# One kernel for two model blocks: inputs laid out by the host, batched modulation, constant products around the norms, and S5's sums on TensorE

## The edit

1. **Inputs laid out by the host.** Every weight block, modulation piece and small table lies in DRAM as it will lie in SBUF: one row of up to 8 KB for each partition. Some forty small loads become single ones (`cols`, `s5_lam`, `s5_b`, `s5_c`, `s5_dq`, `ssm_small`, `positions`, `p`), and the transposes of x, of the column tables, of lambda, of C and of p on TensorE are gone, with their copies.
2. **Batched modulation.** `c_spread` holds silu(c) in one column among zeros, so eight pieces add into different rows of one PSUM tile. ScalarE copies once for eight pieces, and TensorE turns once for eight (`turned_rows`).
3. **Constant products around the norms.** Four, five and eight 128x256 products of constants are put ahead of the sums of norms 1, 5 and 7, and five behind the sums of norms 1 to 8.
4. **S5.** VectorE makes the four products of a part, TensorE adds them with the identity into PSUM (`add_turns`), VectorE scans out of PSUM, and rotates back into a scratch tile. ScalarE copies that into `states`. Gelu takes whole banks, and 16 full transposes (`turn_z`) replace the 64. Half of the tiles are turned ahead of the third output unit. Rows of the glu weights are permuted to match (`Z_ORDER`).

```diff
-            load_stacks(sp, (3,))
-            sp.dma_start(mixT[...].rearrange("p (t a) n -> p t (a n)", t=TT),
-                         dram["x"][0].rearrange("(t p) d -> p t d", p=P)).then_inc(x_here, 16)
+            sp.dma_start(cols[:, :, :], dram["cols"]).then_inc(cols_here, 16)
+            sp.dma_start(xT[:, :, :], dram["x"]).then_inc(x_here, 16)
...
-                sp.dma_start(ring[:, b % RING],
-                             dram[name][kb * KB * P:(kb + 1) * KB * P, nb * NB:(nb + 1) * NB]
-                             .rearrange("(k p) n -> p k n", p=P)).then_inc(w_here[b % RING], 16)
+                sp.dma_start(ring[:, b % RING].rearrange("p a b -> p (a b)"), dram["blocks"][laid_out[b]])\
+                    .then_inc(w_here[b % RING], 16)
...
             def modulation_row(n):
-                act.wait_ge(ada_parts, n - PIECES + 1)
-                if n < ADA_PIECES:
-                    ins = nc.scalar.activation(ada_rows[:, n % KB], SPARE[:, 0:NB], ACT.Copy)
-                if n > PIECES:
-                    ins = nc.scalar.activation(mods[:, 2 * n - 2:2 * n], SPARE[:, NB:NB + 2], ACT.Copy)
-                ins.then_inc(ada_copied, 1)
+                if n % PIECES == 0 and n > PIECES:
+                    act.wait_ge(ada_parts, n - PIECES + 1)
+                    nc.scalar.activation(mods[:, 2 * n - 2 * PIECES:2 * n], SPARE[:, NB:NB + 2 * PIECES], ACT.Copy)\
+                        .then_inc(ada_copied, 1)
+                if n % PIECES == PIECES - 1:
+                    act.wait_ge(ada_parts, n - PIECES + 1)
+                    nc.scalar.activation(ada_rows[:, 0], SPARE[:, 0:NB], ACT.Copy).then_inc(ada_copied, 1)
...
+            copy_states(0); copy_states(1); gelu(0); copy_states(2); gelu(1); copy_states(3); gelu(2)   # one a line
             round_to(first_block["glu"] + 1)
+            round_z(0)
+            gelu(3)
...
+            def idle_products(i, count):
+                for _ in range(count):
+                    nc.tensor.matmul(MISC[2 if i == 5 else 0][:, 0:T], ident, const[:, 0:T], start=True, stop=True)
             def norm_stats(i):
                 if i > 0:
                     pe.wait_ge(rstd_ready, i)
+                idle_products(i, {1: 4, 5: 5, 7: 8}.get(i, 0))
                 for k in range(DT):
                     ...
                 last.then_inc(stat_ready, 1)
+                if i > 0:
+                    idle_products(i, 5)
...
+            def add_turns(n):
+                pe.wait_ge(turned_in, n + 1)
+                if n >= 1:
+                    pe.wait_ge(scanned, n)
+                for ri in range(2):
+                    for i in range(2):
+                        last = nc.tensor.matmul((STAT, MISC[2])[ri][:, :], ident, turns_in[n % 2][:, 2 * ri + i],
+                                                start=(i == 0), stop=(i == 1))
+                last.then_inc(in_psum, 1)
...
                 turn_inputs(n)
+                if n == 4:
+                    add_turns(0)
             for n in range(4):
+                if n < 3:
+                    add_turns(n + 1)
+                if n == 2:
+                    turn_z(0)
                 ps = start_unit("s5_out", n)
...
+            turn_in(0)                                   # VectorE
+            turn_in(1)
+            for n in range(4):
+                scan_and_turn(n)                         # two scans, six products and sums
+                if n + 2 < 4:
+                    turn_in(n + 2)                       # four products
```

More of the change, by code:

```diff
@@ L98, in shape_constants @@
     put("eps", np.full((P, 1), EPS))
-    put("copies", np.full((P, 1), 1.0 / COPIES))
+    put("pieces", (i % COPIES)[:, None] == np.arange(PIECES)[None, :])
     put("halves", (i[:, None] // 64) == (i[None, :] // 64))
@@ L594, in program @@
               + [(qk_copied, n + 1) for n in range(4)] + [(v_ready, 1), (v_ready, 2), (g_ready, 1), (g_ready, 2)])
-        units("w_out", 1, [(x_ready, 4 + n + 1) for n in range(4)])
+        units("w_out", 1, [(x_ready, n + 1) for n in range(4)])
         units("fc1_0", 1, [(hid_relu, n + 1) for n in range(16)])
-        units("fc2_0", 4, [(x_ready, 8 + n + 1) for n in range(4)])
+        units("fc2_0", 4, [(x_ready, 4 + n + 1) for n in range(4)])
         units("s5_in", 1, [(s5_e, n + 1) for n in range(8)])
@@ L607, in program @@
             ready[first_unit["z"] + Z_UNITS.index(("z", n))] = first_block["z"] + n + 1
-        units("ssm_out", 1, [(x_ready, 24 + n + 1) for n in range(4)])
+        units("ssm_out", 1, [(x_ready, 20 + n + 1) for n in range(4)])
         for n in range(4):
@@ L681, in _ @@
                 if b == first_block["fc1_0"] + 2:
[L683 to L700, removed]
+                    sp.dma_start(b_raw, dram["s5_b"]).then_inc(braw_here, 16)
                 if name == "s5_in" and nb == 0:
@@ L1425, in h_arrived @@
+            for n in range(PIECES):
+                pe.wait_ge(ada0_here[n // 2], 32)
+                w = (big, more)[n // 4][:, 2048 * (n % 4):2048 * (n % 4) + 2048]
+                last = partial_rows(n, w.rearrange("p (k n) -> p k n", k=KB))
+            last.then_inc(ada0_parts, 1)
+            pe.wait_ge(ada0_copied, 1)
+            turned_rows(MISC[2][:, 0:2 * PIECES]).then_inc(ada0_columns, 1)
             def h_arrived(i):
                 return lambda k: pe.wait_ge(h_ready, 8 * i + k + 1)
-            pe.wait_ge(x_ready, 4)
@@ L1943, in _ @@
             dve.wait_ge(const_here, 16)
-            dve.wait_ge(cols_psum, 1)
-            for s in range(len(STACKS)):
-                rows = sum(n for _, n in STACKS[s])
-                last = nc.vector.tensor_copy(cols[:, s, 0:rows], MISC[1][:, s * P:s * P + rows])
-            last.then_inc(cols_ready, 1)
-            dve.wait_ge(cols_ready, 1)
-            for p in range(4):
-                dve.wait_ge(x_psum, p + 1)
-                nc.vector.tensor_copy(xT[:, 2 * p:2 * p + 2], pair(PS[p])).then_inc(x_ready, 1)
+            dve.wait_ge(cols_here, 16)
             def modulation(g):
@@ L2335, in _ @@
+            for n in range(2):
+                lower_tiles("glu", n, mixT[:, 2 * n:2 * n + 2], sq[:, 2 * n:2 * n + 2])
+            dve.wait_ge(z_psum, 3)
+            nc.vector.tensor_copy(z_tiles(1, 0), z_turned(0)).then_inc(z_ready, 1)
+            for n in range(2, 4):
                 lower_tiles("glu", n, mixT[:, 2 * n:2 * n + 2], sq[:, 2 * n:2 * n + 2])
@@ L2671, in _ @@
             embedding(1, 8)
-N_STACK_LOADS = sum(2 if name in ("k_norm_w_2", "q_norm_w_2") else 1 for rows in STACKS for name, _ in rows)
 INPUTS = [
@@ L2683, with weights_by_name @@
 ]
+def weights_by_name(inputs):
+    w = {"w_in": inputs["w_in"][0], "w_out": inputs["w_out"][0], "glu_a": inputs["w_glu_a"][0][Z_ORDER],
+         "glu_b": inputs["w_glu_b"][0][Z_ORDER], "ssm_in": inputs["ssm_in_w_2"][0], "ssm_out": inputs["ssm_out_w_2"][0],
+         "kv": inputs["kv_w_2"], "attn_in": inputs["attn_in_w_2"][0], "attn_out": inputs["attn_out_w_2"][0]}
+    for layer in range(2):
+        w[f"fc1_{layer}"], w[f"fc2_{layer}"] = inputs["w_fc1"][layer], inputs["w_fc2"][layer]
+        w[f"ple_gate_{layer}"], w[f"ple_proj_{layer}"] = inputs["ple_gate_w_2"][layer], inputs["ple_proj_w_2"][layer]
+    return w
```

462 lines of the change are left out of this document (218 added, 244 removed).

## The program it belongs to

```python
def first_block(...):            # layer 0: conv + retention mixer; layer 1: S5 mixer
    c_act = silu(c)
    for layer in range(2):
        mod = c_act @ ada_w[layer] + ada_b[layer]      # 6 x 1024 columns: shift, scale, gate, twice
        h = rmsnorm(x, norm_g[layer, 0]) * (1 + scale_m) + shift_m
        x = x + gate_m * mixer(h)
        h = rmsnorm(x, norm_g[layer, 1]) * (1 + scale_f) + shift_f
        x = x + gate_f * (square(relu(h @ w_fc1[layer])) @ w_fc2[layer])
    return rmsnorm(x, norm_f)
# S5: 64 groups of 16 channels, 64 complex states each, one forward and one backward scan over the
#     tokens, y = Re(C_f h_f) + Re(C_b h_b) + D*u, then z = gelu(y), (z @ glu_a) * sigmoid(z @ glu_b)
# second block: Mamba-2 mixer, gated embedding of p, windowed attention with sinks, embedding again
```

## The kernel as it stood

| what | value |
|---|---|
| median of 3 runs (lowest to highest) | 1306.63 us (1305.34 to 1308.78) |
| the profiled execution, its own time | 1302.22 us |
| its span | 1300.4 us |
| busy PE / DVE / ACT / POOL | 1165.5 / 805.9 / 562.9 / 64.1 us |
| mean granted TensorE clock, share of full speed | 0.939 |
| moved by DMA | 244.41 MB, mean 188 GB/s |

### Its profile

How to read it: one execution, slowest core, us unless ns; L and a number is a source line. 1 busy time by engine, 2 the same in 40 slices (tenths; PEclk the granted TensorE clock), 3 DMA queues, 4 the chain that set the end, 5 groups by cost and what they waited for, 6 DMA issues and landing times.

```text
span 1300.4 us, 22252 instructions
## 1 busy us (share of the span) xinstructions
PE 1165.5 (90%) x9506; PEld 1046.9 (81%) x9506; DVE 805.9 (62%) x1384; ACT 562.9 (43%) x927; POOL 64.1 (5%) x79
## 2 busy tenths in 40 slices
PE   4999978999999998458999999799999998977798
PEld 3688656899988886358899999799888988866687
DVE  1157535677768765973666644668879736486535
ACT  2211323455401025433555433556667745476534
POOL 0111010011100000010000000000000000230000
PEclk9799989999999997869999999789999998998799
DMA  9987549889987953997456555235432454341141
GB/s 286 356 264 257 195 165 212 271 287 332 335 276 203 309 204 123 334 195 153 140 186 191 195 193 176 86 116 172 136 98 98 141 184 130 97 130 65 34 162 33
DMA packets 202919, 244.41 MB, mean 188 GB/s; under 512 B 26788, under 2 KB 187268, under 8 KB 198596
## 3 DMA queue, kind: packets, MB, share of 16 engines
q1 hardware_dynamic: 187048, 182.15, 45.7%
q0 software_dynamic: 11472, 42.88, 11.3%
q10 hardware_dynamic: 4300, 17.96, 3.4%
HBM read 224.16 MB, written 18.81 MB: 187 GB/s over the span
## 4 chain that ended last, share of the span: by engine, by line
PE 80%; DVE 9%; DMA 5%; ACT 4%; issue 1%; SPq 1%; DVEq 0%; ACTq 0%
PE ps L1308 16%; PE ps L1301 15%; PE ps L1305 14%; PE ps L1303 14%; PE ps L1358 3%; PE ps L1388 3%; PE ps L1329 2%; DMA ring<-in_w_glu_b 1%; PE ps L1704 1%; DMA ada_w<-in_ada_w 1%; DVE ring_rounded L1927 1%; PE ps L1805 1%; PE ps L1522 1%; DMA more<-in_ada_w 1%; PE ps L1365 1%
## 5 line engine op out<-in xcount | busy, mean ns | idle before, releaser
L1301 PE MATMUL ps<-sq_rounded,w_high_rounded 128*128 128x256 f32 x1216 | 355.2, 292 | 24.1 <-DVE hT_rounded L1934 8.3
L1305 PE MATMUL ps<-sq_rounded,ring_rounded 128*128 128x256 f32 x1216 | 346.2, 285 | 0.0
L1927 DVE TENSOR_TENSOR ring_rounded<-ring,w_high_rounded 128x1024 fp32r<-128x1024 f32 x208 | 246.6, 1227 | 104.0 <-ACT w_high_rounded L793 103.8
L1303 PE MATMUL ps<-hT_rounded,w_high_rounded 128*128 128x256 f32 x1088 | 310.3, 285 | 0.0
L1301 PEld LDWEIGHTS ps<-sq_rounded,w_high_rounded 128*128 128x128 f32 x1216 | 235.8, 194 | 36.1 <-issue 32.8
L793 ACT ACTIVATE w_high_rounded<-ring 128x1024 fp32r<-128x1024 f32 x208 | 208.1, 1051 | 98.7 <-PE ps L1305 79.0
L1305 PEld LDWEIGHTS ps<-sq_rounded,ring_rounded 128*128 128x128 f32 x1216 | 236.2, 194 | 0.0
L1303 PEld LDWEIGHTS ps<-hT_rounded,w_high_rounded 128*128 128x128 f32 x1088 | 211.8, 195 | 0.1
L1301 PE MATMUL ps<-more_rounded,w_high_rounded 128*128 128x256 f32 x448 | 125.8, 281 | 1.6 <-issue 1.3
L1305 PE MATMUL ps<-more_rounded,ring_rounded 128*128 128x256 f32 x448 | 124.9, 279 | 0.0
L1308 PE MATMUL ps<-big,ring 128*128 128x256 f32 x512 | 113.6, 381 | 0.0
(11 more groups left out here) (380 smaller groups left out, 1700.5 us busy)
## 6 DMA issues: line engine op xcount, KB each, us to landing
ring<-in_w_fc SPq DMA_DIRECT2D x64, 1024.0 KB, 5.3
ada_w<-in_ada_w POOLq DMA_DIRECT2D x27, 1024.0 KB, 7.8
ring<-in_ssm_in_w SPq DMA_DIRECT2D x20, 1024.0 KB, 5.4
ada_more<-in_ada_w POOLq DMA_DIRECT2D x13, 1024.0 KB, 7.7
ring<-in_w_in SPq DMA_DIRECT2D x12, 1024.0 KB, 9.3
we_dram<-we_t ACTq DMA_DIRECT2D x8, 1024.0 KB, 8.5
ca_dram<-more ACTq DMA_DIRECT2D x8, 1024.0 KB, 8.7
ring<-we_dram SPq DMA_DIRECT2D x8, 1024.0 KB, 5.5
```

Of the source, the lines that this page charges most:

```text
L1301: nc.tensor.matmul(out, high[:, k, columns], x_high, start=start, stop=False, skip_group_check=True)
L1303: nc.tensor.matmul(out, high[:, k, columns], x_low, start=False, stop=False, skip_group_check=True)
L1305: last = nc.tensor.matmul(out, low[:, k, columns], x_high, start=False, stop=stop, skip_group_check=True)
L1927: nc.vector.tensor_tensor(rounded(w), w, w_high[:, c % 2, ks], ALU.subtract)\
```

## Measured

New time over old: 0.9773, so faster.

The changed kernel takes 1276.54 us (median of 10 runs, 1272.26 to 1282.89), against 1306.8 (10 runs, 1304.56 to 1308.88): a ratio of 0.9773, 95% interval 0.9749 to 0.9797. That is faster by 30 us, inside the range of 1238 to 1280, but 14 us less than the 44.4 forecast. So the two traces differ by only 23.2 us.

The account below looks back on a forecast made before the run. TensorE, on the last-ending chain for 80% of the span, was taken as the bound; eight terms summed to 44.4 us, taking the profiled execution from 1302.2 to 1257.8 and the median from 1306.6 to 1262 us, range 1238 to 1280.

Parts of the forecast that it names:

- The start, 9.5: Loads before w_in: earlier modulation issue and rows at 424 GB/s start w_in 9.5 us earlier, from 3 to 11.
- input rows gain no rate: Rival on the start: it gives only 3 to 4 us, all else the same, so 1268 us; chance 0.17.
- Turned rows, retention and norm 1, 17.5: Batched modulation: 13.3 us for 31 rows in w_in, w_out, fc1_0, fc2_0; 1.5 behind retention; 2.7 at norm 1.
- The 1.5 behind retention: Four turned rows behind retention: an earlier free slot and faster row give 1.5 us, from 0 to 3.
- Transposes, 2.4: TensorE's removed transposes of C and lambda on the dense path save 2.4 us; those of x and p nothing.
- S5, 5: End of S5: glu starts earlier, worth 5 us, from -2 to 15, with near-kernel transfers as the limit.
- the glu transfers, 4.9: In glu: laid-out tables replace loads in 4-byte elements, ending TensorE's waits, worth 4.9 us, from 3 to 5.
- VectorE, not the transfers, bounds S5: Rival on S5: with queues freer for loads, S5 gives 12 to 15 us, so 1253 us; chance 0.15.
- Constant products, 5.1: Around the norms: full clock in the sums of norms 5 and 7 and after, worth 5.1 us, from -9 to 8.
- no gain: Rival on the constant products: they overrun and the clock falls anyway, so 1276 us; chance 0.13.
- The signs: Expected in the changed profile: block steps, norm 1's sums, last scan, glu start, no glu wait, full clock at norms 5, 7.

Follow-up runs that it names:

- e1: The changed kernel with its weight buffers 32 bytes lower in SBUF, at their address in the kernel before: 1262.58 us, ratio 0.966.
- e8: e1 with all weight blocks and modulation pieces laid out in runs of 1 KB, not 8 KB: 1272.33 us, ratio 0.9733.
- e4: The changed kernel with a turned row and two small copies behind every modulation piece again, not once for eight: 1291.92 us, ratio 0.9877.
- e7: e1 with the near kernels of S5's units 2 and 3 loaded earlier, into the free half of big: 1254.77 us, ratio 0.9608.
- e9: e1 with the state-space stage's small tables loaded as in the kernel before, one in 4-byte elements: 1272.39 us, ratio 0.9724.
- e3: The changed kernel without its 57 constant products around the norms: 1279.47 us, ratio 0.9782.
- e10: e7 without the five constant products behind each of norms 1 to 8, the 17 ahead of norms kept: 1255.59 us, ratio 0.961.
- e12: e7 with the weight buffers at 64 mod 128 bytes, not 96, and `gains` moved into `cols`: 1240.49 us, ratio 0.9493.
- e2: The kernel before with `c_act` moved ahead of `cols`, so weights start at the changed kernel's addresses: 1311.93 us, ratio 1.0051.
- e11: e7 with its 32 empty bytes ahead of `ring`, so weights lie at 0 mod 128 as in the changed kernel: 1266.21 us, ratio 0.9694.
- e6: e1 with 32 more empty bytes behind the modulation slots, moving the moving operands to 32 mod 64: 1266.61 us, ratio 0.9676.
- e5: e1 with the 32 empty bytes between `ring` and `w_high`, so only `w_high` lies at 0 mod 64: 1266.15 us, ratio 0.9682.

## Looking back

### Why the prediction was right in kind and 14 us short

e1 has the pace of the kernel before and all else of the change, so stage by stage it is what the sum spoke of. The gain in us of span, between the same points of the traces (sums of the norms):

| stretch | forecast | e1 | changed kernel |
|---|---|---|---|
| to the end of norm 1's sums | 19.7 | 17.0 | 15.9 |
| to norm 2 (fc1_0, fc2_0) | 9.7 | 8.3 | 6.5 |
| to norm 3 (S5, glu) | 9.9 | 8.4 | 7.7 |
| to norm 4 (fc1_1, fc2_1) | 0 | 0.0 | -5.0 |
| to the end | 5.1 | 4.7 | -1.9 |
| sum | 44.4 | 38.4 | 23.2 |

**The term that failed is the one that wasn't there.** The sum counted instructions away and let every instruction left keep its duration. So it had nothing for the 1,536 split products of fc1_1 and fc2_1, and the changed kernel loses 5.0 us there. By products, 3.05 ns each, the last four stretches should lose 2.3, 1.2, 4.7 and 7.0 us, 15.2 in all. e1 less the changed kernel is 1.8, 0.7, 5.0 and 6.6 there, and 1.1 ahead of them. The diff showed the cause in one line (a table of one column became eight), and the prediction read it only as a table. By medians e1 is 44.2 us under the kernel before, and by the traces 38.4. The 5.8 between them are the executions that were profiled: before's lay 4.6 below its median, and e1's 1.2 above. No run shows in which stretch those 5.8 lie, and stage by stage most terms came out smaller than forecast. So that 44.2 meets 44.4 is partly luck.

**The start, 9.5.** 7.9 in the changed kernel and 8.9 in e1 (w_in at 35.11, forecast 33.5). The mechanism is the rate: 419 GB/s, and in 1 KB runs again 349 (e8), which costs 5.1 of e1's 8.9. The other 3.8 (e8's 39.28 against 43.05) come without it; the forecast had 3.3 at 349, from the earlier issue. The Trainium skill's page "DMA: Bandwidth & Descriptors", section "Where 436 GB/s comes from", lets HBM bind at about 358 GB/s; by that rule the term would have been 4, an estimate, and the trace, with 419, does not agree. The rival "input rows gain no rate" falls.

**Turned rows, retention and norm 1, 17.5.** 15.4 (e4). A row was taken at 0.44 us, from its start to the next instruction's; what goes with it is 0.33 for each step in w_in (8.44 and 8.11). By e4's trace against the changed kernel's the 31 rows are worth 3.4 us in w_in, 1.0 in w_out and 6.5 in fc1_0 and fc2_0: 10.9 and not 13.3. Another 3.0 of e4's loss lie between the last piece in w_in and the end of the first w_out block, at a lower granted clock (0.70 and not 0.85 at retention's end). From the last modulation step of w_out to the end of norm 1's sums the changed kernel gains 2.6, of 2.7 forecast. The 1.5 behind retention did not come: the lead at the last modulation step of w_in is 12.5 us (7.9 of the start, 1.2 from a first w_in block that ran faster, 3.4 of ten rows), and at w_out's first product behind retention 12.3. Piece 23 waited 3.84 us for its transfer and took back what the copies gave. "There the next limit is a transfer" was right, and the term should have been nothing.

**Transposes, 2.4.** No run isolates them. fc1_0 and fc2_0 gain 8.3 in e1, where 18 rows and C's transposes should have given 9.7. Less the 6.5 of the rows by e4, that leaves 1.8 for the transposes, of 2.0 there.

**S5, 5, and the glu transfers, 4.9.** Together 8.4. The glu waits of the earlier trace rows, 4.9 together, are gone, which leaves 3.5 for S5. Near kernels decided it, and e7 shows it by taking the wait away: 7.8 us. So the rival "VectorE, not the transfers, bounds S5" falls for this kernel. In e7 the wait left is for ScalarE's copies of what VectorE scanned, which is that rival's case. The small loads are now worth 9.8 and not 4.9 (e9). TensorE lost 1.72 and 3.14 in glu before, and 8.4 in one wait now. That glu stands closer behind S5's loads, so that more of a block's lateness lies open, would explain it and is not shown.

**Constant products, 5.1.** 3 by medians (e3), not clear of noise. The two full-clock sums are there (6.22 and 5.83 become 3.72), 4.6 together, but the e3 trace has 4.6 back between norms 7 and 8. So the rival "no gain" is not excluded; of its reasons, the products behind the norms push nothing that can be told (e10). Those ahead of norm 1 gain nothing. Without them its sums take 3.72 (e3), since the wait of 2.60 ahead of them is gone.

**The signs.** Steps in w_in are 8.11 us (forecast 8.0) and in fc1_0 6.80 in e1 (forecast 6.8) and 6.94 in the changed kernel. The sums of norm 1 end 6.4 us behind the last w_out product, as forecast. The last scan ends at 530.7, which with the lead of 22.4 at norm 2 is 553 on the time scale of the trace before (forecast 555). Glu starts 9.1 us behind the landing of the near kernels and not 12. Inside glu there is no wait.

### What to carry to other kernels

A sum over instructions needs a line for what the edit does to the instructions that stay: an edit that adds or drops a buffer moves the addresses of those behind it, and here 32 bytes were worth 14 us of 1276 (e1), and weights at 64 and not 96 past a multiple of 128 were worth 14 more (e12). So after any edit, compare the pace of an untouched dense stretch first; if it changed, look at buffer addresses before looking for waits. A tiny load in 4-byte elements is priced by what it holds up and not by its bytes (e9), and a load that a crowded stretch waits for belongs in an emptier stretch ahead of it (e7).

### What the runs showed of the hardware

- **The address of the stationary operand changes the pace of dense 128x256 products in the rounded float type.** A trio takes 360 ns with all weights at a multiple of 128 bytes, 350 or 353.3 at 96, and mostly 340 with stretches of 353.3 at 64. At 2.4 GHz these are 864, 840, 848 and 816 cycles, all multiples of 8. Shown for weights in one pair each way (e1, e2), again in e7 and e11, and at a third place in e12. The modulation slots moved with the weights each time, but no trio reads them. Plain float32 products did not change: 7.17 us for the 32 instructions of a w_in block in e7, e11 and e12 alike. The page "TensorE: Matmul & The Clock Gate" of the Trainium skill, section "Back-to-back issue gap", gives 262 cycles for an isolated product of 256 columns and no part to the address; here it is 272 to 288 for each product of a dense stream, a third of a trio.
- **Open:** why; whether the moving operand's address plays a part (in e6 it lies 64 bytes below the weights', modulo 128, as in e12, and has 353.3 almost throughout and not 340, which speaks against the distance alone; 353.3 is a level that e1 and e7 have in stretches); why e5, with two of three reads at the bad address, is nearly as fast as e1; and why one kernel changes between levels from stage to stage (e7: 353.3 in glu, fc1_1 and fc2_1, where e10 with the same addresses has 350.0).
- **Rows of 8 KB load faster than runs of 1 KB:** 419 GB/s against 349 in the same ten microseconds of full DMAs (the changed kernel and e8).
- Two loads of 4 KB in 4-byte elements took 20.5 us to land, and for ten of them the DMA engines were busy (share 0.95 and 1.13) and moved 1 to 2 GB/s (e9). Each of their packets, 64 elements, took 8.8 us: 137 ns for each element.
